# A decode and prefill layer: attention units reordered, taken one deeper, and its weight loads moved

## The chip, the core and the metric

The kernel runs on one core of a Trainium2 chip. The metric is the device time of one execution in microseconds. The core has TensorE (PE; its weight loads are the row PEld), VectorE (DVE), ScalarE (ACT), GpSimd (POOL) and SyncE (SP); each runs its own instruction list in order, and they meet at semaphores. SP and POOL here mostly start DMA transfers. PSUM is used as four slots of 128 x 1024 float32.

## What is computed

One layer of a decoder: 1024 prompt tokens, and one new token for each of 8 sequences with 4096 cached positions. Heads of sparse attention (NSA) and a state space model (S5) run side by side; then come cross-attention and a feed-forward network. Of the prompt's attention (8 heads, 2 key groups, width 64) this matters:

```python
def combine_branches(gates, o_c, o_s, o_w):      # compressed, selected, window
    o = gates[..., 0:1] * o_c + gates[..., 1:2] * o_s + gates[..., 2:3] * o_w
...
def cmp_attention(q, blocks, qpos, table):       # blocks: sums of 32 positions, weighted
    s = jnp.einsum('bsgrd,bcgd->bsgrc', q, blocks[:, :, 0]).astype(jnp.float32) * SCALE + bias.astype(jnp.float32)
    p = masked_softmax(s, (dist >= 0)[:, None, None, :], -1)
    o = jnp.einsum('bsgrc,bcgd->bsgrd', p.astype(q.dtype), blocks[:, :, 1])
...
def ssm_apply(u, h0, ssm_p):
    g = jax.nn.gelu(y)
    out = g * jax.nn.sigmoid(g @ glu_w.astype(f32) + glu_b.astype(f32))
```

With 1024 tokens all 16 blocks are selected for the prompt, so branch 1 is causal attention over everything, branch 2 over a window of 512. For the 8 new tokens the cache is first compressed: blocks of 32 positions are weighted by position and summed. From the compressed scores the best blocks are picked, and their keys and values are gathered.

## The kernel before

The prompt is cut into eight query tiles `i` of 128 tokens. `attention_units` (L82) lists 136 units of work: for each tile one compressed unit for all heads (`br` 0), and for each of 8 heads a selected unit (`br` 1, `i + 1` key tiles of 128) and a window unit (`br` 2, at most 5 key tiles). The tiles are taken from 0 to 7, so the units grow from 1 to 8 key tiles.

All engines walk the same list. In iteration `a` TensorE (L1008) forms the logits of unit `a` (slot `("SC", a)`; two products, since the keys are held as a high and a low half), transposes the exponentials of unit `a - AHEAD` (`("TR", t)`, L1032) and multiplies those of the unit before it by the values (`("PV", t)`, L1050). `AHEAD` is 2. VectorE (L2554) takes the low half of a query two heads ahead, adds the bias and finds the row's extreme (L2603), then scales and adds a value product into `oN` (L2632). ScalarE (L1830) copies transposed weights out of PSUM and takes the exponential (L1850). The weights lie in `Pm`, NPM = AHEAD + 1 buffers. PSUM slots are given in the fixed order of `psum_plan` (L192), each reused four keys later.

Between the units lies the compression of the cache. 32 lines of 1 MB are gathered by POOL (L1519, a ring of three, `gring`). `LINE_AT` names the unit after which VectorE multiplies line `n` by its position rows (`weigh_line`, L2475, called at L2645 as the iteration's last step, every third unit); TensorE sums it by accumulating transposes one unit later (key `sT`, L957, L770), and VectorE adds that two units later (`add_line`). The position rows `posB` are reloaded every eight lines. Then follow `sP` (projection), `sc`, `sps`, `sov`, `ix1` and `ix2`, which pick the blocks; `sps` (L2508) is a chain of small steps on VectorE, at unit 124. After `ix2` POOL starts the gathers of selected rows (`gather`, L1568), 16 of about 1 MB in the same ring of three; gather `n` waits for the transposes `gT` of gather `n - 3` and for VectorE's copy of its values (`selected_values`, L2667).

Ahead of the loop ScalarE and VectorE wait for `states_out`, the four stores of the S5 states, whose staging rows share memory with `summ`; VectorE also waits for `far_ready`, the masked bias of window edges made by POOL (L1558). ScalarE's Gelu of `yF` comes before.

Behind the loop comes the tail, in the order of the list `TAIL` (L124): the gated output product of S5 (`glu`, 4 x 24 matmuls with `glu_w`), the transposes of the attention's output (`n0`), the window branch of the new tokens (`wT`, `wS`, `wP`, `wO`, `wU`), and the selected one (`gT`, `gS`). SP streams weights in one fixed order through a ring of four (L705): `glu_w` is issued behind the loop's last logits, with the window keys and values (`wK`, `wV`) between its second and third part, then `w_out`. The sums `ss` feed three reciprocals on VectorE (L2735). The output product `wo` starts when the new tokens' rows are done.

## Time and profile before

| | us |
|---|---|
| runs | 2094.05, 2099.48, 2092.49; median 2094.05 |
| profiled execution | 2088.38, its span 2086.6 |
| mean granted clock of TensorE | 0.946 of 2.4 GHz |
| busy over the span: PE, DVE, ACT, POOL | 1895.2, 961.9, 653.4, 142.0 |
| DMA | 151.77 MB, mean 73 GB/s |

The profile is one execution. Its times are counted from the span's start. A window's row gives each engine's busy time in that stretch; the granted clock is a share of 2.4 GHz, so that 0.50 is the level of 1.2 GHz. A timeline's row gives start, duration, engine, line, operation and what the engine had waited for. Matmuls overlap, so a matmul's duration is longer than its step from start to start.

### The profile page before, as it was taken

To read this page: it belongs to the slowest core of one execution; us is meant where nothing else is said; L and a number is where in the kernel's file an instruction comes from. 1 tells how busy PE (TensorE), PEld (TensorE's weight loads), DVE (VectorE), ACT (ScalarE), POOL (GpSimd) and SP (SyncE) were. 2 spreads that over 40 slices of the span, in tenths; PEclk is the share of its full clock that TensorE was granted. 3 is DMA by queue.
4 is the path that set the end of the run, shared out by engine and by line. 5 is a ranking of instruction groups with operands and counts; after the bars stand their busy time and mean duration, and the time that the engine had idled before them with its cause. 6 is when DMAs were issued, how large, how long until landed. Compare 5 with 4: busy or idle time off the path is not lost. (4 is left out here: it accounts for less than half of the span.)

```text
span 2086.6 us, 29362 instructions
## 1 busy us (share of the span) xinstructions
PE 1895.2 (91%) x11796; PEld 1662.3 (80%) x11796; DVE 961.9 (46%) x2328; ACT 653.4 (31%) x1262; POOL 142.0 (7%) x211
## 2 busy tenths in 40 slices
PE   6799999677899999867989799899999999999996
PEld 5486556476889998647976668899999999999996
DVE  6936980466777765442240826323232323232325
ACT  4022211733455665542250446111111111111122
POOL 2000110301111000120010400000000000000000
PEclk9899999868999999988989999999999999999997
DMA  6050020424433002971320401111111111111102
GB/s 167 27 174 6 31 83 34 134 101 132 132 122 114 19 2 62 230 165 44 128 81 30 132 1 46 54 43 49 43 49 43 49 45 50 50 47 46 46 16 82
DMA packets 126845, 151.77 MB, mean 73 GB/s; under 512 B 12896, under 2 KB 110352, under 8 KB 120536
## 3 DMA queue, kind: packets, MB, share of 16 engines
q1 hardware_dynamic: 110648, 72.33, 12.1%
q0 software_dynamic: 14336, 72.24, 11.5%
q10 hardware_dynamic: 1728, 5.34, 0.7%
q8 instruction: 95, 1.56, 0.3%
q14 instruction: 38, 0.31, 0.0%
HBM read 141.75 MB, written 12.32 MB: 74 GB/s over the span
## 5 line engine op out<-in xcount | busy, mean ns | idle before, releaser
L762 PE MATMUL PS<-A 128*128 128x64 f32 (+13 forms) x3568 | 640.3, 349 | 23.3 <-issue 15.4
L762 PEld LDWEIGHTS PS<-A 128*128 128x128 f32 (+4 forms) x3568 | 465.1, 184 | 179.9 <-issue 83.1
L1630 ACT ACTIVATE A<-PS 128x256 f32<-128x256 f32 (+18 forms) x397 | 213.4, 551 | 488.3 <-PE PS L762 327.1
L766 PE MATMUL PS<-ident,A 128*128 128x128 f32 (+6 forms) x1466 | 222.3, 293 | 78.1 <-ACT A L1630 25.0
L2164 DVE TENSOR_TENSOR A<-A 128x16 f32<-128x16 f32 (+14 forms) x288 | 215.4, 755 | 122.3 <-ACTq L1975 59.1
L766 PEld LDWEIGHTS PS<-ident,A 128*128 128x128 f32 (+6 forms) x1466 | 176.8, 146 | 110.4 <-DVE A L2164 21.0
L762 PE MATMUL PS<-hH,wL 128*128 128x384 f32 (+1 forms) x1056 | 226.4, 320 | 1.2 <-DVE hL L2164 1.2
L762 PE MATMUL PS<-hH,wH 128*128 128x384 f32 (+1 forms) x1056 | 226.1, 319 | 0.0
L762 PE MATMUL PS<-hL,wH 128*128 128x384 f32 (+1 forms) x1056 | 225.7, 319 | 0.0
L2164 DVE TENSOR_TENSOR wL<-wRaw,wH 128x1024 fp32r<-128x1024 f32 (+2 forms) x76 | 82.2, 1082 | 205.3 <-ACT wH L1630 205.2
L762 PEld LDWEIGHTS PS<-hH,wL 128*128 128x128 f32 x1056 | 171.2, 188 | 2.6 <-issue 1.3
L762 PEld LDWEIGHTS PS<-hH,wH 128*128 128x128 f32 x1056 | 171.7, 188 | 0.0
L762 PEld LDWEIGHTS PS<-hL,wH 128*128 128x128 f32 x1056 | 171.1, 188 | 0.0
L1630 ACT ACTIVATE A<-A,st 128x640 f32<-128x640 f32 (+9 forms) x149 | 116.2, 781 | 72.1 <-DVE st L2603 69.0
L2164 DVE TENSOR_TENSOR A<-A,PS 128x768 f32<-128x768 f32 (+2 forms) x136 | 82.4, 640 | 118.1 <-PE PS L762 115.5
L1630 ACT ACTIVATE wH<-wRaw 128x1024 fp32r<-128x1024 f32 (+2 forms) x76 | 71.7, 943 | 189.4 <-PE PS L762 189.4
L762 PE MATMUL PS<-gH,wL 128*128 128x384 f32 x528 | 114.2, 325 | 8.0 <-DVE A L2987 4.9
L762 PE MATMUL PS<-gH,wH 128*128 128x384 f32 x528 | 111.6, 320 | 0.0
L762 PE MATMUL PS<-gL,wH 128*128 128x384 f32 x528 | 111.3, 319 | 0.0
L2164 DVE TENSOR_TENSOR gRaw<-gRaw,PS 128x768 f32<-128x768 f32 (+1 forms) x44 | 28.5, 688 | 177.7 <-PE PS L762 177.7
L770 PE MATMUL PS<-ident,A 128*128 128x128 f32 x512 | 77.2, 315 | 33.1 <-DVE A L2164 32.9
L770 PEld LDWEIGHTS PS<-ident,A 128*128 128x128 f32 x512 | 68.6, 164 | 37.6 <-DVE A L2164 37.4
(283 smaller groups left out, 1932.9 us busy)
## 6 DMA issues: line engine op xcount, KB each, us to landing
wRaw<-in_ffn_wi SPq DMA_DIRECT2D x44, 512.0 KB, 3.9
wRaw<-in_ffn_wo SPq DMA_DIRECT2D x28, 384.0 KB, 3.1
A<-in_cache_mem_kv POOLq DMA_DIRECT2D x16, 512.0 KB, 4.0
A<-in_x_prompt SPq DMA_DIRECT2D x8, 512.0 KB, 7.1
A<-in_w_in SPq DMA_DIRECT2D x8, 512.0 KB, 9.9
A<-in_xkv SPq DMA_DIRECT2D x8, 512.0 KB, 4.0
A<-bias_by_distance POOLq DMA_DIRECT2D x8, 512.0 KB, 3.9
A<-out SPq DMA_DIRECT2D x16, 256.0 KB, 5.1
```

Source lines behind the costliest of these rows:

```text
L762: return nc.tensor.matmul(out, lhsT=lhsT, rhs=rhs, start=start, stop=stop, skip_group_check=True)
L766: return nc.tensor.transpose(out, in_, ident[b:b + n, b:b + n])
L770: return nc.tensor.matmul(out, lhsT=in_, rhs=ident[:, :], is_transpose=True, start=start, stop=stop, skip_group_check=True)
L1630: return a_.activation(out, in_, func, **kw)
L2164: return v.tensor_tensor(out, a, b, op)
```

## The change

Seven things change. The units of tiles 7, 6, 5, 4 (long) alternate one by one with those of tiles 0, 1, 2, 3 (short). `AHEAD` is 3; `Pm` becomes four buffers, two of half size for the short units, and `cst` two. `weigh_line` is called right behind the bias of its unit, ahead of the weighted sum of the unit before. The waits for `states_out` and `far_ready` move from ahead of the loop to the first use, and the first two queries' high halves ahead of the state copies. The compressed branch's last steps follow more closely, so that `ix2` is at unit 117 instead of 130. `glu_w` leaves the ring, has its own buffers `gluW`, and is issued behind `sov` in the loop; the first output weights wait for `gT` 9. In the tail `gT` 0 to 2 come before `glu` 0, `gT` 10 to 12 before `ss`, and VectorE's copies and state features move to match.

```diff
-AHEAD = 2
+AHEAD = 3
...
+    long = [u for i in range(NT - 1, NT // 2 - 1, -1) for u in tile_units(i)]
+    short = [u for i in range(NT // 2) for u in tile_units(i)]
+    return [unit for pair in zip(long, short) for unit in pair]
...
-BETWEEN.update({SUMS_AT + 3 * 4 * DB + 1 + 2 * b: [("sP", b)] for b in range(DB)})
-BETWEEN.update({122: ["sc"], 124: ["sps", "scT"], 127: ["sov", "ix1"], 130: ["ix2"]})
+LAST_SUM = SUMS_AT + 3 * 4 * DB
+BETWEEN.update({LAST_SUM + 1 + b: [("sP", b)] for b in range(DB)})
+BETWEEN.update({LAST_SUM + DB + n: keys for n, keys in
+                ((3, ["sc"]), (5, ["sps", "scT"]), (8, ["sov", "ix1"]), (11, ["ix2"]))})
...
-TAIL = [("glu", 0), ("gT", 0), ("gT", 1), ("gT", 2)] + [("n0", i) for i in range(4)]
+TAIL = [("gT", 0), ("gT", 1), ("gT", 2), ("glu", 0)] + [("n0", i) for i in range(4)]
...
-TAIL += ["wU", ("gT", 8), ("gT", 9), ("ss", 0), ("ss", 1), "halves"] + [("gT", n) for n in range(10, 14)]
+TAIL += ["wU"] + [("gT", n) for n in range(8, 13)] + [("ss", 0), ("ss", 1), ("gT", 13), "halves"]
...
+        gluW = [at(2048 + 512 * m, 4, P) for m in range(4)]
...
-        Pm = at(38176, NPM, T)
+        Pm = [at(38176, T), at(40224, T // 2), at(39200, T), at(40736, T // 2)]
...
+                    full(sp, "sov")
+                    for m in range(4):
+                        sp.dma_start(gluW[m], glu_w[0][:, m * P:(m + 1) * P].rearrange("(k p) n -> p k n", p=P)).then_inc(glu_in, 16)
                     full(sp, ("SC", len(AT) - 1))
-                elif it >= NS and not first_glu < it < first_glu + NS:
+                elif it >= NS and not first_wo < it < first_wo + NS:
...
-                if it == first_glu + 2:
+                if it == first_wo:
...
                         sp.dma_start(wV[:, b], rows[:, :, 1]).then_inc(nbuf_in, 16)
+                    full(sp, ("gT", 9))
...
-                        if a == 1:
+                        if a == 2:
                             pe.wait_ge(k_lo, 1)
-                        u = i * NH + h
+                        u = HEADS.index((i, h))
...
                 if key[0] == "glu":
-                    dense("glu", [key[1]], [4], lambda k: yF[:, k])
+                    pe.wait_ge(glu_in, 64)
+                    dense("glu", [key[1]], [4], lambda k: yF[:, k], gluW[key[1]])
...
+            for u in range(2):
+                queries_hi(u)
+
             full(act, "st")
...
+                    if b == 0:
+                        act.wait_ge(states_out, 64)
...
-            act.wait_ge(states_out, 64)
...
                 full(dve, key)
+                if n == 0:
+                    dve.wait_ge(states_out, 64)
...
-            dve.wait_ge(states_out, 64)
-            dve.wait_ge(far_ready, NH)
...
                         if br == 2 and i >= 4:
+                            dve.wait_ge(far_ready, NH)
...
+                if a in LINE_AT:
+                    weigh_line(LINE_AT[a])
                 if a - 2 in LINE_AT:
                     add_line(LINE_AT[a - 2])
...
-                if a in LINE_AT:
-                    weigh_line(LINE_AT[a])
                 for key in BETWEEN.get(a, []):
...
-            for n in (8, 9):
+            for n in range(8, 13):
                 selected_values(n)
...
-                selected_values(10 + c)
+                if c < 2:
+                    selected_values(13 + c)
...
-            selected_values(13)
+            selected_values(15)
             own.settle()
-            for k in range(4):
+
+            def state_features(k):
+
...
+            state_features(0)
             softmax_out(3, flatS).then_inc(pw_ready, 1)
+            for k in range(1, 4):
+                state_features(k)
+            weights_lo(0)
```

## Rows read from the trace of the kernel before

**Rows 1.** Windows: us, busy time (instructions) of each engine, granted clock, DMA share, GB/s.

```profile
417.10:461.00 43.90, 33.37 (x178) 30.56 (x178) 27.10 (x116) 15.18 (x57) 4.67 (x5) 0.66 0.28 96
461.00:514.00 53.00, 38.90 (x258) 35.95 (x258) 33.04 (x129) 18.00 (x60) 6.84 (x8) 0.80 0.40 130
514.00:559.60 45.60, 40.30 (x291) 37.11 (x290) 33.10 (x123) 20.94 (x57) 7.55 (x8) 0.89 0.39 126
559.60:610.70 51.10, 45.19 (x353) 41.63 (x352) 38.25 (x127) 24.80 (x59) 5.66 (x6) 0.97 0.37 126
610.70:665.40 54.70, 52.15 (x434) 49.30 (x433) 42.43 (x145) 28.91 (x60) 6.67 (x7) 1.00 0.37 126
665.40:718.80 53.40, 52.67 (x438) 50.15 (x437) 39.45 (x140) 30.62 (x61) 1.87 (x2) 1.00 0.12 41
718.80:769.00 50.20, 50.20 (x414) 48.05 (x413) 30.52 (x129) 33.95 (x72) 0.00 (x0) 1.00 0.01 2
769.00:838.00 69.00, 66.65 (x502) 62.10 (x502) 39.59 (x168) 35.41 (x65) 4.70 (x6) 0.93 0.27 61
838.00:960.00 122.00, 87.30 (x724) 59.04 (x723) 52.98 (x98) 59.13 (x89) 21.63 (x27) 0.86 0.76 169
```

**Rows 2.** Waits of TensorE, 417 to 837: total us, times, longest us.

```profile
PE PS L770 <- DVE A L2164: 32.9, 27, 4.0
```

**Rows 3.** Timeline of TensorE: start, us, instruction [idle before <- releaser].

```profile
594.23 0.50 PE L762 MATMUL PS<-kL,qS 128*128 128x512 f32 x1
...
596.04 0.48 PE L762 MATMUL PS<-kL,qS 128*128 128x512 f32 x1
...
598.90 1.96 PE L770 MATMUL PS<-ident,A 128*128 128x128 f32 x16 [0.86 <-DVE A L2164]
600.62 0.47 PE L762 MATMUL PS<-kL,qS 128*128 128x512 f32 x1
...
621.43 1.99 PE L762 MATMUL PS<-vc,A 20*128 20x64 f32 x16
```

**Rows 4.** DMA view of 820 to 912.

```profile
DMA packets 16979, 20.18 MB, mean 219 GB/s; under 512 B 1082, under 2 KB 15418, under 8 KB 15418
```

**Rows 5.** Line 2603, the bias: ns minimum/median/maximum, first and last start.

```profile
L2603 DVE CUSTOM_DVE_ANT_0 A<-PS,A x96: 279/619/1225, 419.1 to 827.7; 128x128 f32<-128x128 f32 x16, 128x256 f32<-128x256 f32 x16, 128x384 f32<-128x384 f32 x16, 128x512 f32<-128x512 f32 x16
```

**Rows 6.** Timeline of VectorE around one weighed line.

```profile
588.06 0.28 DVE L2632 SCALAR_TENSOR_TENSOR A<-PS,st,A 128x64 f32<-128x64 f32 x1 [0.50 <-PE PS L762]
...
588.33 2.28 DVE L2164 TENSOR_TENSOR A<-A 128x2048 f32<-128x2048 f32 x1
```

**Rows 7.** Timeline of VectorE, the line that waited for its position rows.

```profile
494.32 2.29 DVE L2164 TENSOR_TENSOR A<-A 128x2048 f32<-128x2048 f32 x1 [2.29 <-DMA A<-in_cmp_pos]
```

**Rows 8.** Timeline of ScalarE ahead of the loop.

```profile
406.95 3.64 ACT L1630 ACTIVATE A<-A 128x4128 f32<-128x4128 f32 x1
416.25 0.64 ACT L1630 ACTIVATE qS<-A 64x128 fp32r<-64x128 f32 x2 [5.65 <-DMA out<-A]
```

**Rows 9.** Timeline of TensorE at sps.

```profile
791.70 0.43 PE L762 MATMUL PS<-A,same 64*64 64x128 f32 x2 [2.24 <-DVE A L2473]
```

**Rows 10.** Timelines of TensorE, ScalarE and POOL in the tail.

```profile
834.97 10.01 PE L762 MATMUL PS<-A 128*128 128x64 f32 x50
...
848.55 1.27 ACT L1630 ACTIVATE A<-PS,cols 128x768 f32<-128x768 f32 x2
...
855.79 10.02 PE L762 MATMUL PS<-A 128*128 128x384 f32 x24 [2.35 <-DVE oNT L2164]
...
903.16 10.24 PE L762 MATMUL PS<-A,ones 128*128 128x384 f32 x24 [4.31 <-ACT A L1630]
...
917.69 1.01 POOL L1571 DMA_INDIRECT A<-in_cache_kv_sel,line  x1 [14.15 <-DVE A L2671]
...
926.18 1.82 PE L766 MATMUL PS<-ident,A 121*64 121x121 f32 x8 [10.29 <-DMA A<-new_selected_row]
```

**Rows 11.** Line 1522, the gathers of the loop: issue to landing.

```profile
DMA to landing us min/median/max: 5.4/5.6/9.5
```

More of the change, by code:

```diff
@@ L79, in token_tile, with tile_units, unit_places @@
     return (i * P, P) if i < NT else (T, DB)
-def attention_units():
-    out = []
-    for i in range(NT):
-        out.append((i, 0, 0, 0, 4 * (i + 1)))
-        for h in range(NH):
-            out.append((i, h, 1, 0, P * (i + 1)))
-            k0 = max(0, i - 4) * P
-            out.append((i, h, 2, k0, P * (i + 1) - k0))
-    return out
+def tile_units(i):
+    out = [(i, 0, 0, 0, 4 * (i + 1))]
+    for h in range(NH):
+        out.append((i, h, 1, 0, P * (i + 1)))
+        k0 = max(0, i - 4) * P
+        out.append((i, h, 2, k0, P * (i + 1) - k0))
+    return out
+def attention_units():
+    long = [u for i in range(NT - 1, NT // 2 - 1, -1) for u in tile_units(i)]
+    short = [u for i in range(NT // 2) for u in tile_units(i)]
+    return [unit for pair in zip(long, short) for unit in pair]
+def unit_places():
+    units = {u[0:3]: a for a, u in enumerate(attention_units())}
+    heads = [u[0:2] for u in attention_units() if u[2] == 1]
+    compressed = [u[0] for u in attention_units() if u[2] == 0]
+    return units, heads, compressed
 SUMS_AT = 2
@@ L623, in hymba_step @@
             weights_in(m)
-        first_glu = len(stream)
-        for m in range(2):
-            stream.append((glu_w[0][:, m * P:(m + 1) * P], 4, ("glu", m, 1)))
-        for m in range(2, 4):
-            stream.append((glu_w[0][:, m * P:(m + 1) * P], 4, ("glu", m, 1)))
         first_wo = len(stream)
@@ L777, in next_weights, with dense @@
                 return wring[:, it % NS]
-            def dense(stage, tiles, kts, rhs):
+            def dense(stage, tiles, kts, rhs, weights=None):
                 for m in tiles:
@@ L787, in dense @@
                     for n, kt in enumerate(kts):
-                        w = next_weights()
+                        w = weights if weights is not None else next_weights()
                         for kk in range(kt):
@@ L1763, in _, with queries_hi @@
             own.settle()
+            def queries_hi(u):
+                i, h = HEADS[u]
+                lo = 64 * (h % 2)
+                if u >= QS:
+                    full(act, ("SC", PLACE[HEADS[u - QS] + (2,)]))
+                f(qS[lo:lo + 64, u % QS], qT[lo:lo + 64, h // 2, i * P:(i + 1) * P]).then_inc(q_hi, 1)
+            for u in range(2):
+                queries_hi(u)
             full(act, "st")
@@ L1815, in _ @@
             f(yF, yF, ACT.Gelu_apprx_tanh).then_inc(gelu_ready, 1)
-            act.wait_ge(states_out, 64)
             n_at = len(AT)
-            def queries_hi(u):
-                i, h = u // NH, u % NH
-                lo = 64 * (h % 2)
-                if u >= QS:
-                    full(act, ("SC", unit_number((u - QS) // NH, (u - QS) % NH, 2)))
-                f(qS[lo:lo + 64, u % QS], qT[lo:lo + 64, h // 2, i * P:(i + 1) * P]).then_inc(q_hi, 1)
-            for u in range(2):
-                queries_hi(u)
             for a in range(n_at + AHEAD + 1):
```

48 lines of the change are left out of this document (24 added, 24 removed).

## The prediction

> **What bounds the kernel now.** I read the windows by stage first [rows 1]. The attention loop runs from 417.1, the first head's QK product, to 838.0, the last weighted sum added: 420.9 us. Its first eight windows are the eight query tiles in today's order, cut at each tile's compressed unit. In them TensorE's busy time and clock climb together: 33.37 of 43.90 us at a mean granted clock of 0.66 for tile 0, 50.20 of 50.20 at 1.00 for tile 6. 1.00 is the 2.4 GHz level; 0.66 means that most of that tile ran at 1.2 GHz. VectorE is busy 283.5 us in the eight windows and ScalarE 207.7, so neither fills the loop. The view of waits names what TensorE lacks: 32.9 us in 27 waits before the transposes that sum a weighted cache line (L770), released by VectorE's multiply [rows 2]. So the loop is short of TensorE work while the tiles are short, and bound by TensorE while they are long.
>
> What the loop needs of TensorE at full clock, from start to start [rows 3]: a unit of four key tiles takes 596.04 - 594.23 = 1.81, 0.453 per tile; tile 6, with no idle, took 50.2, less 3.9 for its compressed unit, for 8 x (7 + 5) = 96 tiles, 0.482 per tile. There are 288 + 240 = 528 tiles: 239 to 255, I take 247. A compressed unit's 16 value products take 1.99 to their end, its eight transposes half of a line's sixteen, 0.86, its 16 products, of at most 32 columns, I put at 1.05: 3.9 in all; eight are 31. A line's transposes take 600.62 - 598.90 = 1.72; 32 are 55. The eight sP products and the six small steps after them I put at 8 (about 70 matmuls at the 0.11 of the value products). Sum 341, against 420.9 used: 80 us are stalls and low clock, nearly all in the first four tiles and at sps.
>
> The tail, 838 to 960, is another stage: the DMA engines moved 20.18 MB at 219 GB/s in 820 to 912 without a pause [rows 4].
>
> **The change part by part.** *Order.* Units of tiles 7 to 4 alternate with those of 0 to 3. Every 34 units now hold 120, 128, 136 and 144 key tiles, so each stretch asks of TensorE what tile 3 asks today. Work is only moved: the 341 stay.
>
> *One unit deeper.* TensorE transposes a unit's weights three iterations after its logits, not two. A pair of units is 3.65 + 0.62 at its most uneven (0.45 per tile plus a little for one-tile units), so the exponential of a long unit (bias at most 1.225 [rows 5], the exponential about as much) has over 5 us, but PSUM keeps its four slots: a TR slot is that of the logits one unit before, so VectorE can't fall more than a unit behind. I give depth alone nothing.
>
> *Line weighed behind the bias.* Today VectorE waits for the value product (0.50), adds it, and only then multiplies for 2.28; TensorE stood 0.86 for that [rows 3, 6]. Now the multiply starts at once, so the 0.5 wait and 0.4 of small operations lie behind it: the 0.86 should go. The step queues behind it: the reciprocal, the weighted sum PV, the gate product and the next bias. Who waits for these is PSUM: the PV slot is reopened four keys later, and the next logits slot needs the bias. In the most uneven stretch VectorE needs for a line period (three units) 3 x 0.4 fixed, 1.5 query halves of 0.3, biases 1.9 (three of 0.28 to 1.22) and 2.7 for the line, 6.3 to 6.8; TensorE needs 7.5. So TensorE is late last, by 10%, and short collisions will remain: I take 0.25 per line, 8 us, with bounds 0 and 0.86 (27 us). Position rows are reloaded at three lines; today VectorE waited 2.29 for one when the period was short [rows 7]; periods are now 7.5 us, shorter than in today's long tiles, and the wait lies ahead of the PV sum: 3 x 1.3 = 4, bounds 0 and 7.
>
> *Start.* VectorE and ScalarE no longer wait for the stored states ahead of the loop; ScalarE did until 416.25 [rows 8]. Gelu still holds ScalarE from 406.95 to 410.6, then a table load, so the first exponential comes at 412, and the first line's sum still waits for the states, landing at 416.2, whose PSUM slot TensorE needs at its sixth logits. What gets done before 417 is four or five logits, two transposes, one value product and one line: 8 us saved, bounds 4 and 12. The wait for the far bias moves to the fifth unit, when its eight selects are done. The first units will run partly at the low level: +5, bounds 0 and 12 (tile 0 today lost 15 that way).
>
> *Compressed branch.* sps keeps VectorE's chain of some 7 us; TensorE stood 2.24 there and the clock fell after it (0.93 in that window) [rows 1, 9]. It moves from unit 124 to 111, among units half as long, with one more in flight: 10 us, as today's 11; bounds 5 and 17.
>
> Loop: 341 - 8 + 8 + 4 + 5 + 10 = 360, ending at 777 instead of 838: -61.
>
> *Gated weights and gathers in the loop.* The 4 x 256 KB of glu_w are issued behind sov, and three selected gathers at unit 117 instead of 130: both land while the DMA engines idle (0.00 to 0.27 busy in the last two loop windows [rows 1]), and 4 MB, 18 us at 219 GB/s, leave the tail's transfers. If that cover is gone, glu 0 waits, at most 5 us. But the tail isn't set by bytes alone. Today glu 0 fills TensorE right behind the loop, and ScalarE, busy with eight squares and roots, reads it only at 848.55; glu 1 starts at 855.79 [rows 10]. Now gT 0 to 2 come first, take three of four PSUM slots, and glu 0 needs two: it waits for ScalarE's first copy, 11.5 us behind the loop's end, and takes about the 10.02 that glu 1 takes today after an idle. Glu 1 then starts some 23 behind the end, not 17.8, but no longer cold: +4. On the other side, gather 13 was issued at 917.69 after a 14.15 wait for VectorE's copies behind the reciprocals, and TensorE stood 10.29 for it at 926.18. Copies 8 to 12 now stand ahead of the reciprocals. In exchange gT 12 stands ahead of ss, which started at 903.16 and now waits for gathers 11 and 12, beside the four output-weight loads held back to gT 9: some 4 us later. Net of both -10 + 4 = -6. Features moved behind the softmax (3.7 us) and weights_lo (1.2) lie under gP and gO (8 us of TensorE): nothing; uncovered, 5. Tail: +4 - 6 = -2, bounds -12 and +9.
>
> Sum -63. The profiled execution took 2088.4 (span 2086.6), the median of the runs is 2094.05, 5.7 above it; I take that distance as it is: 2094 - 63 = 2031.
>
> A rule for the tail: the Trainium skill (DMA: Bandwidth & Descriptors, Queues, rings and completion order) says that each DMA engine takes turns between queue rows. By it the output weights on SP's row would take turns with POOL's gathers; this is the tail rival below. No row here shows the turns.
>
> **The rivals.** *Lines still stall.* If VectorE, at 90% of TensorE's need, collides as at tile 3 now, each line costs 0.86: +19, 2050. For it: multiply and bias share one engine in order; against: the wait of 0.50 is what made it late.
>
> *The tail loses.* The four output-weight loads, 2.1 MB, 9.6 us at 219 GB/s, go between gT 9 and gT 12 and delay gathers 11 and 12 by all of it: tail +8 instead of -2, 2041. Against: today such loads ran beside gathers 6 to 10, and TensorE waited for none of these.
>
> *The mean is no better than tile 3.* The new mix is tile 3's load; tile 3 took 51.10 for a need of 8 x 3.6 + 3.9 + 9.8 = 42.5. At that ratio the loop takes 410, and with the start and tail 2081. For it: it is a measured stage. Against: most of its excess is the line stall that is treated.
>
> A rule by which the clock would not come back: the Trainium skill (TensorE: Matmul & The Clock Gate, A second HAM failure mode: psum-queue depth-cycling) says that small idles between groups while cycling PSUM make the clock oscillate. What it would do here is the clock of tiles 2 and 3, 0.89 and 0.97, in the whole loop: 341/0.97 or 341/0.89, +11 or +42, the range of this rival. The trace speaks against it: tiles 4 and 5 had 2.55 and 0.73 us of idle and kept 1.00 [rows 1].
>
> *Slower than before.* With the multiply ahead of the weighted sum and the next bias, VectorE's period becomes TensorE's: PE stands for the whole 2.28 at all 32 lines (73 us for my 8, +65), and the tail loses (+10): 2031 + 75 = 2106. It decides from 2.0 us per line on; the first lines in one-tile units came near that. Against: a period has 7.5 us of TensorE work.
>
> *It doesn't do what it says.* TensorE, made faster, meets the gathers: a line's rows land 5.6 us (at most 9.5) after their issue [rows 11], and each is asked for two periods ahead. Were they to set the pace with one in flight and its 1 us of issue, transposes and multiply behind it (5.6 + 1.0 + 1.7 + 2.3 = 10.6 per line), 32 lines and the 38 units behind them (81 + 10) would give 430: the loop is as long as now, 2094. Against: the ring holds three.
>
> **How the numbers follow.** Chances: forecast 0.50; lines stall 0.19; tail loses 0.13; like tile 3 0.08; slower 0.05; not as it says 0.05. Best ends together (-8, -4, -5, -5, -10) give about 2005, but seldom all; I put the low end at 2010. The high end takes in the line stall with part of the tail's +10: 2062. A measurement here can tell some 0.3%, 6 us, from no change. Faster 0.91, same 0.04, slower 0.05.
>
> **What would show it.** Right: windows over the new loop of equal length for equal unit counts, TensorE over 94% busy at 0.97 or more from the second stretch; the wait of L770 on VectorE under 10 us; last weighted sum at 770 to 785; glu 0 starting 11 us behind it; no 10 us wait at gT 13. Wrong: a clock below 0.9 in the middle, VectorE busy above 90%, long waits of logits or transposes for the bias, ss waiting for a gather over 10 us.

## The result, and the profile after

The changed kernel takes 2069.01 us (median of 4 runs, 2067.55 to 2077.29) beside 2093.27 for the kernel before (4 runs, 2091.89 to 2099.48): a ratio of 0.9887, 95% interval 0.9868 to 0.9906. It is 24 us faster, not the 63 of the forecast, and outside the range. The profiled execution took 2070.34, span 2068.6.

| stretch (profiled executions) | before | after | difference | forecast |
|---|---|---|---|---|
| loop: 417.1 to the last weighted sum | 420.9 | 398.5 | -22.4 | -61 |
| tail: from there to the last operand of the output product | 122.8 | 128.3 | +5.5 | -2 |

The windows of the new loop between its compressed units (the first four, answering [rows 1]), and of the tail:

```profile
417.10:514.90 97.80, 86.42 (x631) 80.40 (x631) 66.04 (x242) 44.56 (x107) 11.59 (x12) 0.91 0.35 114
514.90:617.70 102.80, 92.42 (x733) 87.55 (x732) 74.31 (x266) 49.08 (x114) 13.23 (x14) 0.95 0.36 119
617.70:715.40 97.70, 92.21 (x755) 87.39 (x754) 74.54 (x269) 53.92 (x122) 8.55 (x9) 0.98 0.27 93
715.40:815.60 100.20, 95.55 (x714) 89.05 (x714) 59.03 (x285) 58.62 (x136) 4.68 (x6) 0.90 0.22 55
815.60:944.00 128.40, 87.04 (x724) 59.18 (x722) 53.16 (x100) 59.71 (x91) 21.03 (x27) 0.82 0.69 151
```

TensorE was to be busy over 94% at 0.97 or more from the second window on. It is busy 90% at 0.95, 94% at 0.98, 95% at 0.90. The waits of TensorE in the loop (total us, times, longest), which answer [rows 2]:

```profile
PE PS L783 <- DVE A L2654: 21.4, 20, 2.1
PE PS L775 <- DVE A L2180: 3.6, 10, 0.8
PE PS L779 <- DVE st L2622: 3.3, 4, 2.7
PE PS L783 <- DVE A L2180: 2.4, 1, 2.4
```

The 32.9 us of [rows 2] for the multiply are now 23.8 us, nearly all under another name: L2654, the weighted sum. The two timelines show one line, VectorE first ([rows 6]), then TensorE ([rows 3]):

```profile
457.54 2.29 DVE L2180 TENSOR_TENSOR A<-A 128x2048 f32<-128x2048 f32 x1
459.74 0.15 DVE L2636 RECIPROCAL st<-st 128x1 f32<-128x1 f32 x1
459.82 0.26 DVE L2654 SCALAR_TENSOR_TENSOR A<-PS,st,A 128x64 f32<-128x64 f32 x1
```

```profile
458.34 0.33 PE L775 MATMUL PS<-A 128*128 128x64 f32 x2
460.22 1.94 PE L783 MATMUL PS<-ident,A 128*128 128x128 f32 x16 [1.55 <-DVE A L2654]
```

The multiply starts right behind the bias, as the change has it. But the weighted sum now stands behind it, and that sum opens the PSUM slot that the line's transposes (L783) take: four slots go round in the order of the keys, and the key four places ahead of the line's is the value product of the unit before. VectorE frees the slot by 460.1 (459.82 + 0.26), TensorE begins at 460.22 after 1.55 us idle. One wait took the place of another.

**An account of the loop.** Two numbers can be read from the profiled execution of each kernel. Idle is the length of the loop less TensorE's busy time. The low clock costs (1 - granted clock) times the width, summed over windows of 4 us. What remains of the length is called the work at full clock. The three add up by their definition; the test is whether the third stays the same.

| kernel | loop | idle | low clock | work |
|---|---|---|---|---|
| before | 420.9 | 41.5 | 37.8 | 341.6 |
| after | 398.5 | 31.9 | 25.4 | 341.2 |
| multiply put back | 409.0 | 40.2 | 26.2 | 342.6 |
| two units of depth | 393.6 | 29.8 | 20.0 | 343.9 |
| rising order | 405.4 | 35.0 | 31.2 | 339.1 |
| sums later, ahead of the multiply | 420.1 | 33.8 | 45.5 | 340.9 |
| multiply in halves | 394.9 | 21.0 | 29.4 | 344.5 |
| an eighth of the multiply | 375.9 | 8.0 | 31.1 | 336.8 |
| choice of blocks in four | 390.2 | 28.6 | 18.6 | 343.0 |
| compressed units apart | 392.0 | 26.5 | 23.9 | 341.6 |
| last combination | 387.2 | 23.3 | 20.4 | 343.5 |

The 341 of the prediction stands in all of them, within 5. An idle moment inside a stretch at the low clock is counted in both columns. Counted over busy time alone, the low clock cost 32.4 before and 23.3 after, and the work is 347.0 and 343.3. Where a loop is much longer, this makes the work too small: 332.5, 329.3 and 327.9 in the three kernels at 2167 to 2183 us below.

One profile says little about the low clock. The three runs that change only the tail (below) have the loop of the changed kernel; beside its 25.4 they lost 22.6, 24.7 and 30.8 to the low clock, with idle 32.0 to 33.8 beside 31.9. So a difference of under some 8 us in the low clock shows nothing.

The gain was to come from idle and low clock: of 79 us the forecast left 19, 57 remained.

Part of the low clock lies in stretches where TensorE has hardly a gap (windows of 5 us of the changed kernel; the clock stands third from the right):

```profile
520.00:525.00 5.00, 5.00 (x33) 4.71 (x32) 4.56 (x13) 2.07 (x5) 0.00 (x0) 0.74 0.01 3
525.00:530.00 5.00, 4.16 (x35) 3.47 (x33) 3.75 (x17) 3.06 (x7) 0.94 (x1) 1.00 0.51 169
530.00:535.00 5.00, 5.00 (x35) 4.77 (x34) 3.08 (x9) 2.78 (x7) 0.00 (x0) 0.78 0.11 44
535.00:540.00 5.00, 5.00 (x24) 4.74 (x24) 1.20 (x4) 0.00 (x0) 0.45 (x1) 0.54 0.00 0
540.00:545.00 5.00, 5.00 (x44) 4.88 (x43) 3.98 (x11) 3.37 (x8) 0.49 (x1) 1.00 0.61 210
```

Here the compressed units of tiles 6 and 1 lie side by side; their sixteen-product value rows end at 535.6, and the line's transposes behind them take 3.67 us for the usual 1.94. Waits are not far off, though: one of 1.22 us ends at 513.00, one of 0.84 at 527.54.

```profile
532.37 3.31 PE L775 MATMUL PS<-vc,A 8*128 8x64 f32 x16
535.61 3.67 PE L783 MATMUL PS<-ident,A 128*128 128x128 f32 x16
```

**The tail.** TensorE; VectorE; SyncE's output-weight loads; POOL's gathers 10 and 12 ([rows 10]):

```profile
825.84 9.12 PE L775 MATMUL PS<-A 128*128 128x384 f32 x24 [7.79 <-ACT A L1644]
...
880.63 1.54 PE L779 MATMUL PS<-ident,A 121*64 121x121 f32 x8 [4.04 <-DMA A<-new_selected_row]
890.15 1.82 PE L779 MATMUL PS<-ident,A 121*64 121x121 f32 x8 [7.98 <-DMA A<-new_selected_row]
895.27 1.82 PE L779 MATMUL PS<-ident,A 121*64 121x121 f32 x8 [3.29 <-DMA A<-new_selected_row]
899.10 10.04 PE L775 MATMUL PS<-A,ones 128*128 128x384 f32 x24 [2.01 <-ACT A L1644]
```

```profile
909.76 2.55 DVE L2756 RECIPROCAL A<-A 128x384 f32<-128x384 f32 x1 [14.09 <-ACT A L1644]
```

```profile
876.62 72.48 SPq L760 DMA_DIRECT2D wRaw<-in_w_out  x6
```

```profile
868.46 1.00 POOL L1585 DMA_INDIRECT A<-in_cache_kv_sel,line  x1 [0.30 <-issue]
...
879.60 1.00 POOL L1585 DMA_INDIRECT A<-in_cache_kv_sel,line  x1 [0.30 <-issue]
```

The gathers 10, 11 and 12, issued at 868.46, 877.74 and 879.60, are there at 880.6, 890.1 and 895.3, 12 to 16 us later, while four loads of 512 KB, issued from 876.62, share the DMA engines with them. TensorE waits 4.04, 7.98 and 3.29, its clock stands at 0.50 (windows 886 to 896), and the sums of squares start 83.5 us behind the loop's end, 65.1 before the change. The reciprocal follows at 94.2 behind the end, 76.0 before. The 10.29 at gather 13 is gone, as forecast.

### The profile page after: what moved, and what is told of

It reads as the page before. It is cut to its first block and busy times, and to the rows that moved or that the text cites. A ratio compares the mean times of both kernels' runs of the same rounds, so it can differ in the third digit from the quotient of the medians.

```text
span 2068.6 us, 29362 instructions
## 1 busy us (share of the span) xinstructions
PE 1884.2 (91%) x11796; PEld 1653.8 (80%) x11796; DVE 958.5 (46%) x2328; ACT 655.8 (32%) x1262; POOL 141.8 (7%) x211
## 5 line engine op out<-in xcount | busy, mean ns | idle before, releaser
L1644 ACT ACTIVATE A<-PS 128x256 f32<-128x256 f32 (+19 forms) x397 | 213.8, 551 | 465.4 <-PE PS L775 326.3
L779 PE MATMUL PS<-ident,A 128*128 128x128 f32 (+7 forms) x1466 | 221.6, 293 | 90.6 <-ACT A L1644 26.2
L779 PEld LDWEIGHTS PS<-ident,A 128*128 128x128 f32 (+7 forms) x1466 | 176.1, 147 | 121.6 <-DVE A L2180 20.8
L1644 ACT ACTIVATE A<-A,st 128x640 f32<-128x640 f32 (+8 forms) x149 | 116.5, 783 | 81.3 <-DVE st L2622 75.8
L1644 ACT ACTIVATE gH<-gRaw 128x1032 fp32r<-128x1032 f32 x22 | 23.5, 1067 | 229.9 <-DVEq L2963 229.9
L775 PEld LDWEIGHTS PS<-gH,wL 128*128 128x128 f32 x528 | 85.2, 189 | 13.9 <-issue 13.9
```

Source lines behind the costliest of these rows:

```text
L775: return nc.tensor.matmul(out, lhsT=lhsT, rhs=rhs, start=start, stop=stop, skip_group_check=True)
L779: return nc.tensor.transpose(out, in_, ident[b:b + n, b:b + n])
L1644: return a_.activation(out, in_, func, **kw)
```

## The experiments

Times are medians of 4 to 10 runs. A ratio is to the kernel before, which ran beside each group at 2090.4 to 2093.5; its 95% interval stands in brackets. "The changed kernel" is 2069.01.

**Sums one unit later.** Is the place of the transposes the fault?

```diff
-BETWEEN = {a + 1: [("sT", n)] ...
+BETWEEN = {a + 2: [("sT", n)] ...
-                if a - 2 in LINE_AT:
-                    add_line(LINE_AT[a - 2])
+                if a - 3 in LINE_AT:
+                    add_line(LINE_AT[a - 3])
```

> The changed kernel with one edit: a line's sixteen transposes (sT) and the sum of their result stand one unit later, everything else as it is. Theory (place): TensorE waits 21.4 us in 20 waits at these transposes for VectorE's weighted sum, because the PSUM slot that they take is that of the value product of the unit before, and its weighted sum now stands behind the 2.28 us multiply. One unit later the slot is that of the next value product, whose sum does not stand behind a multiply, and the multiply itself has been done for a unit. Then the wait at the transposes falls below 4 us, and with a part of the low-clock time the loop is 20 to 35 us shorter: 2035 to 2049. Rival (throughput): VectorE is busy 70 to 75 of 100 us and late everywhere; the waits move to the next unit's logits or transposes in full, and the time stays at 2065 to 2072.

2167.52, ratio 1.0353 (1.0308 to 1.0397): both wrong. Waits of TensorE; VectorE; TensorE:

```profile
PE PS L775 <- DVE A L2180: 47.9, 23, 2.9
PE PS L775 <- DVE A L2508: 15.5, 7, 2.5
```

```profile
457.78 2.29 DVE L2180 TENSOR_TENSOR A<-A 128x2048 f32<-128x2048 f32 x1
459.98 0.42 DVE L2508 COPY A<-PS 128x256 f32<-128x256 f32 x1
```

```profile
460.46 0.47 PE L775 MATMUL PS<-kL,qS 128*128 128x128 f32 x1 [2.02 <-DVE A L2508]
```

Lines come every three units, so "three units later" put the sum (L2508) behind the next line's multiply, and the next logits need the slot that it frees: they wait 2.02 us for 0.42 of work. The wait at the transposes themselves is gone, as the place theory has it, but the loop grew to 489.5: idle 69.1, low clock 88.0. With four slots in fixed order, a step moved by one place meets a new neighbour.

**The same with the sum ahead of the multiply.**

```diff
-                if a in LINE_AT:
-                    weigh_line(LINE_AT[a])
                 if a - 3 in LINE_AT:
                     add_line(LINE_AT[a - 3])
+                if a in LINE_AT:
+                    weigh_line(LINE_AT[a])
```

> The changed kernel with a line's transposes and sum one unit later, as in the run of sums one unit later, but on VectorE the sum of the last line now stands ahead of the multiply of the next. That earlier run put that sum behind the multiply (both fall into the same unit, since lines come every three), and the next unit's logits, whose PSUM slot the sum opens, waited for it: 47.9 us in 23 waits and 15.5 in 7. Theory (place): with the sum ahead of the multiply nobody waits for anything behind the multiply for a whole unit: the weighted sum behind it opens the slot of the logits two units on. The waits of TensorE for VectorE in the loop fall from 31 us to under 10, and with them some of the 26 us lost to the low clock: 2030 to 2048. Rival (throughput): TensorE waits elsewhere for a late bias; waits stay above 22 us and the time is 2060 to 2072.

2089.58, ratio 0.9982 (0.9963 to 1.0001), 20 slower than the changed kernel and outside both ranges. The wait at the transposes is gone, but TensorE waits 15.2 us in 21 waits at the logits two units on (for the weighted sum) and 12.9 in 16 at the weights' transposes (for the bias): idle 33.8 for 31.9. Nearly all of the 20 us is low clock, 45.5 for 25.4. The waits moved, as the rival has it, and waits alone do not tell the time.

**The multiply put back.**

```diff
-                if a in LINE_AT:
-                    weigh_line(LINE_AT[a])
                 if a - 2 in LINE_AT:
...
                             .then_inc(dve_gate, 1)
+                if a in LINE_AT:
+                    weigh_line(LINE_AT[a])
```

> The changed kernel with the line's multiply put back behind the gate product, at the end of VectorE's work for the unit. Theory: the move took away only VectorE's wait for the value product and three small operations ahead of the multiply, and put the weighted sum behind it, so a line gains 0.3 to 0.6 us by it: undone, the waits at the line's transposes end at the multiply again and come to 33 to 43 us, and the time is 10 to 20 us longer, 2079 to 2089. Rival: the move gained nothing, since one wait took the place of the other: 2065 to 2073. Were it the 0.86 per line that the prediction assumed, it would be 27 us or more: 2096.

2082.10, ratio 0.9954 (0.9936 to 0.9972): 13.1 us in the medians, 0.41 per line, with intervals that allow some 9 to 19. In the profiles the loop is 10.5 us longer, 8.3 of it idle (40.2 for 31.9), 0.26 per line. The wait at the transposes ends at the multiply again, 27.5 us in 26. So the move was worth at most half of the 0.86 that the prediction took away at first, before its 0.25 for collisions.

**An eighth of the multiply.** The kernel weighs only two of the sixteen groups of columns and leaves the rest of each line unweighted; it prices the multiply.

```diff
-                tt(r, r, posB... .to_broadcast([P, 2 * ROWS, NKV, HD]))
+                tt(r[:, 0:2], r[:, 0:2], posB...[:, 0:2] .to_broadcast([P, 2, NKV, HD]))
```

> The changed kernel with VectorE's multiply of a cached line done on two of its sixteen groups of columns only (the rest of the line enters unweighted, so part of the compressed keys and values is left out of the weighing); its place, its waits and everything else stay. It prices the multiply: about 0.4 us in place of 2.28, 32 times. Theory (multiply): the waits of TensorE in the loop, 33.7 us, and most of the 26 us lost to the low clock come from the 2.28 us for which VectorE does nothing else; where it is inserted only decides which wait ends last. Then the waits fall to 8 to 12 us, the clock loss to about 12 (start and the choice of blocks), and the time is 2025 to 2040. Rival (order): the stalls come from the uneven units, whose bias and exponential alternate between short and long; then only the waits at the line's transposes, 23.8 us, shrink by half, and the time is 2050 to 2060.

2044.47, ratio 0.9751 (0.9711 to 0.9792), 25 faster, between the two ranges. The waits do what the theory says, 33.7 to 7.9, and none of note is left at the transposes:

```profile
PE PS L779 <- DVE st L2622: 2.8, 3, 2.3
...
PE PS L783 <- DVE A L2180: 0.5, 1, 0.5
```

The clock does not: it costs 31.1, where the theory had 12 (the whole multiply had 25.4). The windows of 4 us from 588 on, at a pair of compressed units (591.96 and 594.85), show TensorE full and the clock at half:

```profile
588.00:592.00 4.00, 4.00 (x39) 3.93 (x38) 2.17 (x12) 1.48 (x4) 0.94 (x1) 1.00 0.03 10
592.00:596.00 4.00, 4.00 (x48) 3.90 (x48) 2.56 (x13) 1.82 (x5) 0.00 (x0) 0.91 0.75 262
596.00:600.00 4.00, 4.00 (x22) 3.97 (x23) 1.93 (x10) 1.18 (x3) 0.00 (x0) 0.50 0.00 0
600.00:604.00 4.00, 3.97 (x25) 3.69 (x23) 1.27 (x4) 0.66 (x2) 0.94 (x1) 0.74 0.13 23
```

This is the clearest case in the record: from 524 to 595 TensorE was idle for 0.80 us in all, its three waits for VectorE at most 0.2 each, and at 595 the clock still fell. So a wait is not needed for it.

**The multiply in halves.** Two of 1.15 us, the first a unit earlier.

```diff
+                for half in range(2):
+                    if a + 1 - half in LINE_AT:
+                        weigh_line(LINE_AT[a + 1 - half], half)
```

> The changed kernel with a line's multiply cut into two halves of 1.15 us: the first one unit earlier (behind the sum of the last line), the second where the whole stood. Transposes, sum and PSUM slots stay where they are. Theory (length): only half of the multiply stands ahead of the weighted sum that opens the slot, so the wait at the line's transposes shrinks by 1.1 us wherever it is longer, from 23.8 us in 21 waits (mean 1.1) to under 8; the waits in the loop come to 15 to 22 us and the time to 2045 to 2058. Rival (capacity): VectorE's work per line period is the same, so it is as late as before in another place: 2064 to 2072. The run with an eighth of the multiply, 2044.5, is the floor for the first.

2071.69, ratio 0.9915 (0.9891 to 0.9939). The wait at the transposes fell from 23.8 to 4.7, that for the bias rose to 8.0:

```profile
PE PS L779 <- DVE st L2626: 8.0, 12, 2.7
...
PE PS L783 <- DVE A L2180: 2.8, 1, 2.8
...
PE PS L783 <- DVE A L2659: 1.9, 7, 0.5
```

Idle went from 31.9 to 21.0, so the length theory is right as to waits. The median did not follow; it lies in the rival's range. In the profiles the loop is 3.6 us shorter: 10.9 less idle, against 4.0 more low clock and 3.3 more work, each of these two within what one profile leaves open.

**The multiply on GpSimd.** POOL waits for the gather, multiplies and counts `weighted`; VectorE's weigh_line is left out.

> The changed kernel with the multiply of the cached lines given to GpSimd, which works 38 us of the 398 in the loop; all the work is done. By its own rows GpSimd takes 2.35 us for a product of 128x1024, so some 4.7 for a line, of a line period of 12. Theory (multiply on VectorE): as in the run with an eighth of the multiply, the waits fall to 8 to 12 us and the time is 2025 to 2042, up to 3 us above that run. Rival: GpSimd, which also issues the gathers and reloads the position rows, becomes late, or slows VectorE while both work on the same memory, so that VectorE's bias and TensorE's waits grow: 2060 or more.

2183.11, ratio 1.0438 (1.0405 to 1.0472). That is slower than the kernel before, as the rival has it. POOL does its 32 products in 4.54 us each. VectorE does not get past them (POOL, then VectorE):

```profile
614.46 4.54 POOL L1558 TENSOR_TENSOR A<-A 128x2048 f32<-128x2048 f32 x1 [5.17 <-DMA A<-in_cmp_pos]
...
620.20 4.54 POOL L1558 TENSOR_TENSOR A<-A 128x2048 f32<-128x2048 f32 x1
```

```profile
615.07 0.42 DVE L2190 TENSOR_TENSOR A<-A,PS 128x256 f32<-128x256 f32 x1
615.40 0.16 DVE L2644 RECIPROCAL st<-st 128x1 f32<-128x1 f32 x1
615.66 0.28 DVE L2662 SCALAR_TENSOR_TENSOR A<-PS,st,A 128x64 f32<-128x64 f32 x1
615.86 3.15 DVE L2190 TENSOR_TENSOR st<-st,gates 128x1 f32<-128x1 f32 x1
...
620.25 4.52 DVE L2190 TENSOR_TENSOR st<-st,gates 128x1 f32<-128x1 f32 x1
```

While POOL multiplies from 614.46 to 619.00, VectorE's operations with one input in PSUM (0.42, 0.28) or a single tensor (0.16) run at their usual length. A product of 128x1 with both inputs in SBUF, 0.15 us elsewhere, takes 3.15 and 4.52 and ends with POOL's. Between 600 and 710 the gate product has a mean of 1105 ns. The Trainium skill (GPSIMD Engine Reference, 1. Specifications) says that GpSimd shares its SBUF interfaces with VectorE, and contends with VectorE's instructions of two SBUF inputs. This trace agrees, with 4.52 for 0.15. The slots waited for the bias behind it: TensorE 51.6 us in 21 waits. The loop has idle 81.8 for 31.9 and low clock 81.0 for 25.4. The same with two more edits (choice of blocks in four, sums behind gather 10) is 2167.18, 1.0344 (1.0285 to 1.0404): 16 faster than GpSimd's multiply alone, far outside its forecast.

> GpSimd weighs the lines (as in the run before this), the choice of blocks is cut into four parts over four units (measured alone at some 5 us faster), and the sums of squares stand behind gather 10 on TensorE, with one copy of the selected values behind each reciprocal. If the parts add: the run with GpSimd's multiply less 5 for the split and less 0 to 6 for the sums, 2015 to 2035. Rival: with the loop shorter the tail's gathers, 1 MB each, start no earlier than the choice of blocks, and the tail is longer by what the split gains; then it equals the run with GpSimd's multiply within 3 us.

**Depth, and the order.** `AHEAD = 2` with three full weight buffers; then, on top, `attention_units` in rising order.

> The changed kernel with the pipeline back at two units between logits and transposes, three full weight buffers, the alternated order kept. The prediction gave the depth nothing: 2066 to 2072. Rival: with long units beside short ones the exponential of a long unit (1.15 us, behind ScalarE's copy of 1.0) is uncovered when the units around it are short, about 0.3 us in each of the 60 pairs that have a long one: up to 20 us slower, 2080 to 2090, with waits of the transposes for ScalarE.

2067.84, 0.9881 (0.9861 to 0.9901). The depth is worth nothing that these runs can tell, as predicted.

> The changed kernel with the query tiles in rising order, 0 to 7, and the pipeline back at two units (the deeper one needs the alternation for its buffers; depth alone was measured at nothing). So it prices the alternation. Theory: of the 23 to 24 us gained the earlier multiply accounts for 13 (measured by putting it back), the start for 5 to 8 and the tail for -5, which leaves 5 to 12 to the alternation: 2074 to 2081. Rival: alternating short and long was the main thing, as the prediction had it, worth 25 or more: 2094 and up. Or it brings nothing, since VectorE's work per line period stays and only the mean is evened: 2066 to 2072.

2084.27, 0.9972 (0.9957 to 0.9987): the alternation is worth 16.4 us in the medians, more than the theory's 5 to 12 and less than the rival's 25. In the profiles it is 11.8 of the loop: idle 5.2 and low clock 11.2, less 4.8 of work. With the multiply's 13.1 and the tail's -5.5, the 16.4 make the 24 that were measured. That the sum meets it so closely is luck, since each median has an interval of several us and the moved start is in none of the three.

**The choice of blocks in four parts over four units.** The softmax at unit 110, the choice at 111 and 112, the page arithmetic at 113.

> The changed kernel with VectorE's and ScalarE's work for the compressed scores and the choice of blocks cut into four parts in four units running (the softmax one unit earlier, the two halves of the choice and the page arithmetic one and two later), no work left out. In the changed kernel TensorE waits 1.7 us for the softmax and 2.7 for the bias queued behind the choice, and then runs at 0.50 of the clock from 747 to 767: half of 20 us is lost. Theory: without a stall of over 1 us the clock stays up; 10 to 14 us faster, 2055 to 2059. Rival: the clock falls there for another reason (the many short steps of these units), and only the 4.4 us of waits go: 2063 to 2066.

2063.86, 0.9871 (0.9842 to 0.9900). The 1.7 us wait for the softmax is gone and the 2.7 one for the bias down to 1.5; the clock is still low from 748 to 768. By the trace the rival is right: only the waits go. The medians can't decide: the interval reaches from the theory's range to the changed kernel.

**Compressed units apart.** Two units of depth; eight long units, then long and short in turn, eight short ones.

```diff
-    return [unit for pair in zip(long, short) for unit in pair]
+    middle = [unit for pair in zip(long[8:], short) for unit in pair]
+    return long[:8] + middle + short[len(long) - 8:]
```

> The changed kernel with the pipeline at two units (measured at nothing by itself: 2067.84) and the short units begun eight units later: eight long units first, then long and short in turn, eight short ones last. So the compressed units of a long and a short tile no longer stand side by side, and all else of the alternation stays. Theory (pairs): behind the pairs the clock falls although TensorE is busy (in the kernel with two units at 512 to 524, 532 to 536 and 616 to 624); with the compressed units apart these falls go, the low clock costs 8 to 12 us in place of 19.7, and the time is 2056 to 2062. Rival: the clock falls after waits and not after compressed units; then it falls elsewhere, and the time is 2065 to 2072.

2064.13, 0.9880 (0.9859 to 0.9901): 3.7 less than depth two alone, which is not clear of noise, and not from the clock (23.9 for 20.0). The pairs theory fails. Compressed units start at 489.46, 539.36, 590.76 and 638.85, and the clock is low at 492 to 500 (where TensorE also waits 1.49), 552 to 560, 600 to 608 and 652 to 660, three times right behind the unit's value products. But the unit at 692.2 has no fall behind it (660 to 705 at 1.00), and in the last combination below, with the same order, the one at 591.5 has none either. Nor do the units of tiles 4 to 6 in the kernel before, which start at 610.70, 665.40 and 718.80: 610.70 to 769.00 ran at 1.00 [rows 1]. Nor does the changed kernel's last pair, at 715.4 and 718.6 (715 to 745 at 1.00). So a compressed unit in a full TensorE is often followed by a fall, and is not enough for one.

**Dead products between the thin ones.**

```diff
                         for h in range(NH):
                             lo, c = ...
+                            mm(s[:, 128:512], kH[:, 0, 0:P], kH[:, 0, 0:384])
...
+                            mm(s[:, 512:896], kH[:, 0, 0:P], kH[:, 0, 0:384])
                             ins = mm(s[:, h * HD ...
```

> The changed kernel with work added: ahead of each of the sixteen thin products of a compressed unit (eight of at most 32 columns, eight of 64) TensorE computes one dead product of 128x384 into a part of the same PSUM slot that nobody reads. 128 dead products of some 0.17 us are 22 us of work in the loop. Theory (thin products): the clock falls behind the compressed units because these leave TensorE nearly unused for 4 to 7 us although it counts as busy; with the dead products between them the falls at 516 to 540 and 620 to 628 go, the low clock costs 10 to 16 us in place of 25.4, and the time is 2078 to 2084 in place of the 2091 that the added work alone would make. Rival: the falls have another cause; the low clock still costs 22 or more and the time is 2087 to 2093.

2181.71, 1.0428 (1.0404 to 1.0453): the time decides nothing between the two, since the added work was mis-sized. TensorE, and its windows of 4 us:

```profile
540.18 0.44 PE L775 MATMUL PS<-kH 128*128 128x384 f32 x1
540.55 0.40 PE L775 MATMUL PS<-kcT,A 64*128 64x28 f32 x2
540.88 0.69 PE L775 MATMUL PS<-kH 128*128 128x384 f32 x1
541.50 0.63 PE L775 MATMUL PS<-kcT,A 64*128 64x28 f32 x2
```

```profile
536.00:540.00 4.00, 4.00 (x24) 2.92 (x22) 0.00 (x0) 0.00 (x0) 0.93 (x1) 1.00 0.30 66
540.00:544.00 4.00, 4.00 (x15) 2.96 (x16) 0.59 (x2) 0.26 (x1) 0.00 (x0) 0.61 0.47 197
544.00:548.00 4.00, 4.00 (x19) 3.64 (x18) 1.76 (x8) 0.41 (x2) 0.00 (x0) 0.50 0.00 0
548.00:552.00 4.00, 4.00 (x11) 2.60 (x11) 0.00 (x0) 0.00 (x0) 0.00 (x0) 0.50 0.00 0
```

A dead product and its thin one take 0.70 us together (540.18 to 540.88) where the thin one alone takes 0.13 (eight in 1.08, below), so 0.57 were added and not 0.17; for 128 of them that makes an estimated 73 us at full clock, where the time rose by 113. Still, TensorE is full from 536 to 552 and the clock goes from 1.00 to 0.50 in the middle of the one unit, 5 to 6 us after a wait of 1.22 that ended at 534.99. The dead products did not keep the clock up.

**The tail.** Output weights held to gT 12; then the sums of squares behind gather 9 with the copies behind the reciprocals; then glu 0 first as well.

> The changed kernel with the first four output-weight loads held back to the transposes of gather 12 instead of 9. Theory: these 2.1 MB keep the DMA engines full from 876 to 898 and delay gathers 10 to 12 (landing 12 to 16 us after their issue); TensorE waits 4.0, 8.0 and 3.3 us for them and its clock falls to 0.50 ahead of the sums of squares. Later loads take 8 to 12 us of these waits away, the sums of squares start 8 to 12 us earlier, and the time is 2057 to 2063. Rival: the gathers are paced by their issue, which waits for VectorE's copies; the loads only share idle time, and the time stays within 3 us of 2069.

> The changed kernel with the sums of squares back behind gather 9 on TensorE, and VectorE's copies 10 to 15 back between and behind the reciprocals (weights of the gated units, features behind the softmax and output weights stay as changed). Prediction's step: this reorder was worth -6 (10 won at gather 13, 4 lost), so undone it gives 2075. What the trace of the changed kernel shows instead: the sums of squares start 83.5 us behind the loop's end and not 65.1, the last softmax 106.2 and not 100.8. Theory: the reorder loses, undone the time is 2062 to 2066. A third way: both orders are paced by the 1 MB gathers and the time stays at 2068 to 2071.

> The changed kernel with the order of the tail as before: glu 0 ahead of the selected keys' first transposes, the sums of squares behind gather 9, the copies behind the reciprocals; the gated units' weights in the loop, the held output weights and the features behind the softmax stay as changed. With the sums alone put back the profile had 122.0 us from the loop's end to the first output product in place of 128.1. Theory: glu 0 first gives back the 4 us that the prediction took for it: 118 from the loop's end, and 2058 to 2063. Rival: glu 0 lies beside ScalarE's eight squares either way and the gathers set the pace: 122, and the time stays at 2062 to 2066.

| kernel | time | loop's end to first output operand | sums of squares start |
|---|---|---|---|
| before | 2093.27 | 122.8 | 65.1 |
| after | 2069.01 | 128.3 | 83.5 |
| weights held to gT 12 | 2068.80 (ratio 0.9863 to 0.9896) | 124.1 | 80.5 |
| old sums | 2068.30 (0.9848 to 0.9928) | 122.2 | 65.0 |
| old sums, glu 0 first | 2063.70 (0.9852 to 0.9893) | 119.0 | 61.7 |

With the weights held back, gathers 10 to 12 are there 8 to 12 us after their issue in place of 12 to 16, and TensorE still waits 3.16, 4.57 and 3.67 for them. By the traces, one of each kernel, the new place of the sums costs 6.1, that of glu 0 3.2, and with both undone the rest of the tail's change (weights in the loop, early gathers, features behind the softmax) is worth 3.8 (119.0 for 122.8). In the medians only the whole shows, 5.3, and that barely: its interval overlaps the changed kernel's 0.9868 to 0.9906.

**What helped, together.** Two units, the choice in four, the old tail; then with the compressed units apart.

> The parts that helped, together: two units of depth, the choice of blocks cut in four over four units (2063.86 alone), and the tail's old order. If they add: 5 from the choice and 6 to 10 from the tail off 2067.8, so 2052 to 2057. Rival: the choice gives 5 and the tail, whose gathers it starts no earlier, gives it back: 2060 to 2063.

2055.37 (2045.62 to 2062.82), 0.9821 (0.9788 to 0.9854): in the range of parts that add, though one of the four runs, 2062.82, lies in the rival's. The four runs fall in the order of their mean clock, 0.960 to 0.950.

> The parts that helped (two units of depth, the choice of blocks in four parts, the old order of the tail; 2055.37 together) with the compressed units apart, which gave 3.7 by itself. If they add: 2048 to 2054. Rival: the split of the choice already took that, and the order ends in eight short units whose work ScalarE and VectorE pace: 2055 to 2060.

2052.28 (2049.41 to 2054.89), 0.9803 (0.9778 to 0.9828): the fastest of the kernels that do all the work, 17 below the changed kernel and 41 below the one before. The 3 us to the last combination are not clear of noise.

## Why the prediction was wrong

The forecast for the loop missed by 38.5 us and that for the tail by 7.5. The largest single term is the stall at the weighed lines.

- **Loop need, 341**: right, within 5, in the eleven kernels of the account.
- **The forecast against the account.** Lines +8, measured 21.7 inside the window. Position rows +4; VectorE waited 0.6 for them, and no wait of TensorE shows it. Other waits for VectorE 0, measured 5.5. The choice of blocks (sps) 10, measured 14.6 (4.4 of waits, 10.2 of low clock from 745 to 770), within its bounds. Low clock at the start 5, measured 6.7; low clock in the middle 0, measured 8.5. With 341.2 of work these make 398.2 for the 398.5 read.
- **Start, -8**: not found. Ahead of 417.1 TensorE did the logits of the first four units (the last at 407.51) and one unit's transposes (413.08, 1.89 us at the low clock), an estimated 3 us more work at full clock than before the change. The first line's transposes came at 417.32 and the first value product at 422.09, where the prediction had a line and a value product ahead of 417. Before the change TensorE stood idle for 11.8 us until 417.12, and the window opens behind that.
- **"The 0.86 should go ... I take 0.25 per line"** is the step that failed. It named what queues behind the multiply and that "the PV slot is reopened four keys later", but put that reopening down as a slack. It is the very slot of the line's transposes. Measured: 23.8 us of waits there, 0.74 per line; the move gained at most 0.41 of the 0.86. Its rival (lines still stall, 0.86, 2050) was the nearest to the truth on this term, and the 21.7 lie inside the bounds of 0 and 27.
- **"The first units will run partly at the low level: +5"** as the whole cost of the clock outside sps failed next. I read tile 0's low clock as the price of short units, and 1.00 in tiles 4 to 6 as the state of a full TensorE. Of the 8.5 us in the middle 1.7 lie around a wait of 2.06 us, at 493 to 501; the others have TensorE nearly full, and the run with an eighth of the multiply has such a fall with next to none. The range's high end took in the lines and the tail, and no clock but in one rival: "the mean is no better than tile 3", 2081, which named this loss and had the chance 0.08. The truth lies between it and 2050.
- **That rival's rule.** The Trainium skill (TensorE: Matmul & The Clock Gate, A second HAM failure mode: psum-queue depth-cycling) says that small idles between groups of matmuls make the clock oscillate. The run with sums later, ahead of the multiply, fits it: nearly the same idle, in more and smaller waits, and 20 us more of low clock. The run with an eighth of the multiply does not: idle 8.0 and low clock 31.1. What makes the clock fall is not settled by these runs: neither a wait nor a compressed unit accounts for all the falls.
- **The tail.** Glu 0 +4: right (3.2). "Some 4 us later" for ss: failed, 18.4. The mechanism was in part the rival's, output weights beside the gathers, at 0.13: holding them longer took 3.0 off the 18.4 and 4.2 off the tail. The rest is the place behind gathers 10 to 12 itself, for which TensorE then still waited 11.4 us in all. "Against: TensorE waited for none of these" leaned on gathers 6 to 10, for which it had not come early. The 10 us at gT 13 did go. Net +5.5 for -2, inside the bounds.
- **Sums in the prediction.** The best ends that it lists come to 1999, not "about 2005" (2031 - 32). The 2081 of the tile 3 rival takes in the tail's -2 but not the start's -8 and +5; with these it is 2078. ScalarE's busy time in the eight windows is 207.8, not 207.7. None of these changes an argument.
- **Right**: depth nothing; position rows small; weights in the loop hidden; VectorE below 90%; not slower.

## What to carry to other kernels

Split a stage into idle, what the low clock costs, and the work that remains, and see whether the last stays the same from kernel to kernel: an edit that wins in the first can lose it in the second. Read several executions of one kernel before a difference in the low clock is believed. When a long operation is moved ahead of a short one, ask which buffer the short one frees and who takes that buffer next, by the list of keys and not by the engines' load. A step moved by whole units also needs a look at what it now shares its unit with.

## What was not expected of the hardware

- The clock fell to 0.50 with TensorE busy 4.00 of 4.00 us (588 to 600 with an eighth of the multiply; 540 to 552 with dead products), both times in or right behind compressed units. Other compressed units, in the kernel before above all, have no such fall.
- A thin product (64x28) and a dense one (128x384) in turn take 0.70 us a pair, where the compressed unit's eight thin ones alone take 1.08 (at 514.87 in the changed kernel) and a dense 128x512 starts the next 0.23 later (508.70 to 508.93).
- A GpSimd product of two SBUF tensors holds VectorE's products of two SBUF tensors until its end (4.52 us for 0.15), and leaves those with PSUM or one tensor alone.
- Runs of one kernel on one chip differ by 17 us (2045.62 to 2062.82) with the mean clock, 0.960 to 0.950, in the first combination, and by 24 (2153.52 to 2177.09, 0.929 to 0.917) in GpSimd's with two more edits.
